# Mixture of experts with the experts sorted by token count, each loaded once, float32 weights used unsplit in column strips

### What does this kernel compute?

```python
def hier_moe(h, router_g, router_g_b, router_e, router_e_b, w_gate, w_up, w_down):
    ...
    g_logits = (xt @ router_g + router_g_b).astype(f32)
    g_prob = jax.nn.softmax(g_logits, axis=-1)
    _, g_top = lax.top_k(g_logits, 1)
    ...
    top_v, top_i = lax.top_k(e_sel, TOP_K_INNER)
    top_w = jax.nn.softmax(top_v, axis=-1) * p_group
    ...
    for gi in range(N_EXPERT_GROUPS):
        hid = jax.nn.silu(jnp.einsum('td,edf->tef', xt, w_gate[gi])) * jnp.einsum('td,edf->tef', xt, w_up[gi])
        hid = hid * gates[:, gi, :, None].astype(hid.dtype)
        out = out + jnp.einsum('tef,efd->td', hid, w_down[gi]).astype(f32)
```

### Which lines change?

The router's selections are counted per expert, and the experts are ranked by count; expert 0 is given rank 0 whatever its count. `pick` holds the row of each rank's weights, and block loads read it at run time, so each expert's three blocks are loaded once, 96 in all. Ranks 0 to 3 are dense jobs D over all 256 tokens, in two units each. Ranks 4 to 7 are jobs F with room for 128 tokens, ranks 8 to 15 four jobs B of two experts with room for 64 each, ranks 16 to 31 four jobs Q of four experts with room for 32 each. In B and Q each expert's tokens are a strip of the stationary operand's columns, and its output goes to the same strip of PSUM partitions. Weights and activations of the MoE's up and down products are float32 as they are, with no high and low parts. Each sparse job's result is scattered by itself. The blocks land in eight slots, four of the ring and four that the split parts took. From the ninth on, odd blocks are issued by ScalarE from its own instruction stream, even ones by SyncE. The order of the weights in memory is the same but for where the MoE rows lie.

```diff
+MOE_JOBS = ["D0", "Q0", "B0", "F0", "D1", "Q1", "B1", "F1", "D2", "Q2", "B2", "F2", "D3", "B3", "F3", "Q3"]
+MOE_BATCHES = "QBF"
+MOE_FIRST = {"D": (0, 1), "F": (4, 1), "B": (8, 2), "Q": (16, 4)}
+
+
+def moe_ranks(job):
+    first, n = MOE_FIRST[job[0]]
+    return [first + n * int(job[1]) + j for j in range(n)]
+
+
+MOE_UNITS = []
+for _job in MOE_JOBS:
+    MOE_UNITS += [(_job, 0), (_job, 1)] if _job[0] == "D" else [(_job, None)]
...
+def _moe_counts():
+    loads, step, n = [], {}, 0
+
+    def up(u, part):
+        nonlocal n
+        job, f = MOE_UNITS[u]
+        if not f:
+            loads.extend((job, part, j) for j in range(len(moe_ranks(job))))
+        n += 1
+        step["up", u, part] = n
+
+    def down(u):
+        nonlocal n
+        job, f = MOE_UNITS[u]
+        if not f:
+            loads.extend((job, 2, j) for j in range(len(moe_ranks(job))))
+        for half in range(2 if f is None else 1):
+            n += 1
+            step["down", u, half] = n
+
+    for u, part in ((0, 0), (0, 1), (1, 0), (1, 1)):
+        up(u, part)
+    down(0)
+    for u in range(1, len(MOE_UNITS)):
+        dense = MOE_UNITS[u][1] is not None
+        for part in range(2):
+            if u + 1 < len(MOE_UNITS):
+                up(u + 1, part)
+            if part == (0 if dense else 1):
+                down(u)
+    return loads, step, n
+
+
+MOE_LOADS, MOE_STEP, MOE_STEPS = _moe_counts()
...
+        MSLOT = [ring[:, s_, :] for s_ in range(RING)] + [under[:, BLK * s_:BLK * s_ + BLK] for s_ in range(2 * PREP)]
...
+        def expert_load(eng, engine, i, n):
+            job, part, j = MOE_LOADS[n]
+            row, r = MOE_ROW[i] + part, moe_ranks(job)[j]
+            if r:
+                row = row + nc.values_load(pick[0:1, r:r + 1], engines=[engine], min_val=0, max_val=3 * EXPERTS - 3,
+                                           skip_runtime_bounds_check_because="three times the number of an expert, one of 32")
+            s_ = n % MOE_SLOTS
+            eng.dma_start(MSLOT[s_], d["stream"][bass.ds(row, 1)].rearrange("a p n -> (a p) n")).then_inc(m_landed[s_], 16)
+
+        def strips(job):
+            n = len(moe_ranks(job))
+            return [slice(P // n * j, P // n * (j + 1)) for j in range(n)]
 
...
+            def expert_loads(i, before):
+                for n, (job, part, j) in enumerate(MOE_LOADS):
+                    if n >= MOE_SLOTS and n % 2:
+                        continue
+                    s = n % MOE_SLOTS
+                    if n >= MOE_SLOTS:
+                        sp.wait_ge(m_step, MOE_STEPS * i + moe_last(MOE_LOADS[n - MOE_SLOTS]))
+                    elif s < RING:
+                        let_go(max(m for m in range(before) if m % RING == s))
+                    else:
+                        sp.wait_ge(tile_ready["lo"], LAST_READ[("rwo", "dilo")[i]][1])
+                    if n == 3:
+                        front(sp, "dve", i, "pick")
+                    expert_load(sp, mybir.EngineType.SP, i, n)
+
...
+                def up(u, ks):
+                    job, f = MOE_UNITS[u]
+                    t = ps[:, u % 2, :]
+                    if ks[0] == 0 and u - 2 in MOE_NTH:
+                        pe.wait_ge(ev("m_pT"), len(MOE_SPARSE) * i + MOE_NTH[u - 2] + 1)
+                    for k in ks:
+                        part = k // 4
+                        if k % 4 == 0 and not f:
+                            moe_landed(pe, i, job, part)
+                        W = [moe_weights(job, part, j, 4) for j in range(len(moe_ranks(job)))]
+                        if f is None:
+                            if k == 0:
+                                pe.wait_ge(ev("m_xa"), 12 * i + 4 * moe_sparse(u)[0] + 4)
+                                pe.wait_ge(ev("m_xd"), 15 * i + 5 * moe_sparse(u)[0] + 5)
+                            b, at = moe_sparse(u)
+                            for j, a in enumerate(strips(job)):
+                                last = mm(t[a, :], XT[:, b, k, at + a.start:at + a.stop], W[j][:, k % 4, :], start=k == 0, stop=k == C - 1,
+                                          skip_group_check=True)
+                        else:
+                            for h in (0, 1):
+                                last = mm(t[:, S * h:S * h + S], W[0][:, k % 4, S * h + P * f:S * h + P * f + P], hf[:, k, :],
+                                          start=k == 0 and h == 0, stop=k == C - 1, skip_group_check=True)
+                        if k % 4 == 3:
+                            last.then_inc(m_step, 1)
+
...
+                def down(u):
+                    job, f = MOE_UNITS[u]
+                    W = [moe_weights(job, 2, j, 2) for j in range(len(moe_ranks(job)))]
+                    if f is None:
+                        pe.wait_ge(ev("m_hT"), len(MOE_SPARSE) * i + MOE_NTH[u] + 1)
+                    else:
+                        pe.wait_ge(ev("m_hid"), len(MOE_UNITS) * i + u + 1)
+                    if not f:
+                        moe_landed(pe, i, job, 2)
+                    if f is None:
                         for n in range(2):
-                            for j, (a, c) in enumerate(((0, 0), (0, 1), (1, 0))):
-                                last = mm(t[n], h[a][:, f, :], w[c][:, f, 512 * n:512 * n + 512], start=e % INNER == 0 and f == 0 and j == 0,
-                                          stop=e % INNER == INNER - 1 and f == 1 and j == 2)
-                            if e == JOBS - 1 and f == 1:
-                                last.then_inc(half_used, 1)
-                        if e < JOBS - 1:
-                            last.then_inc(half_used, 1)
-
-                def scatter(g):
+                            for ff in range(2):
+                                for j, a in enumerate(strips(job)):
+                                    last = mm(ps[a, 2 + n, :], MH[u % 2][:, ff * P + a.start:ff * P + a.stop], W[j][:, ff, 512 * n:512 * n + 512],
+                                              start=ff == 0, stop=ff == 1, skip_group_check=True)
+                            last.then_inc(m_step, 1)
+                        return
                     for c in range(C):
-                        if c % 4 == 0:
-                            m = y0 + AUX + 2 * g + c // 4
-                            pe.wait_ge(free("y", m), m // 2 + 1)
+                        o = tile("hi", HI[name] + c // 2)[:, (c % 2) * S:(c % 2 + 1) * S]
+                        last = mm(o, W[0][:, f, c * P:(c + 1) * P], MT[u % 2], start=False, stop=False, skip_group_check=True)
+                    last.then_inc(m_step, 1)
+
...
+                def gather(b):
+                    front(pe, "dve", i, f"places{b}")
+                    for k in range(C):
+                        if b == 0:
+                            wait_part(name, k)
+                        if k >= 2 and k % 2 == 0:
+                            pe.wait_ge(ev("m_xa"), 12 * i + 4 * b + k // 2)
+                        elif k >= 2:
+                            pe.wait_ge(ev("m_xd"), 15 * i + 5 * b + k // 2)
+                        for n, (tt, h) in enumerate(((0, 0), (0, 1), (1, 0), (1, 1))):
+                            last = mm(ps[:, 2 + k % 2, :], XKt[h][:, tt, k * P:(k + 1) * P], Pm[b][:, tt, :], start=n == 0, stop=n == 3)
+                        last.then_inc(ev("m_gathered"), 1)
...
+                up(0, range(0, 4))
+                front(pe, "dve", i, "sel")
+                for tt in range(2):
+                    last = nc.tensor.transpose(A[E_, tt * P:(tt + 1) * P], SEL[:, tt, :], ident)
+                last.then_inc(ev("m_front_pe"), 1)
...
+                up(0, range(6, 7))
+                front(pe, "dve", i, "perm")
+                mm(B[0:1, 128:160], amask("rows3")[E_, :], PERM[E_, :], start=True, stop=True)
+                for tt in range(2):
+                    last = mm(B[:, 160 + 32 * tt:192 + 32 * tt], MPT[E_, tt * P:(tt + 1) * P], PERM[E_, :], start=True, stop=True)
+                last.then_inc(ev("m_front_pe"), 1)
+                up(0, range(7, 8))
+                up(1, range(0, 1))
...
+                gather(0)
+                cleared(name)
+                down(0)
+                owed = None
+                for u in range(1, len(MOE_UNITS)):
+                    if u + 1 < len(MOE_UNITS):
+                        if u + 1 in MOE_BATCH_AT and MOE_BATCH_AT[u + 1]:
+                            if owed is not None:
+                                y_gone(owed)
+                            gather(MOE_BATCH_AT[u + 1])
+                        up(u + 1, range(0, 4))
+                    if u in MOE_NTH:
+                        flip(u)
+                    else:
+                        down(u)
+                    if u + 1 < len(MOE_UNITS):
+                        up(u + 1, range(4, 8))
+                    if owed is not None:
+                        scatter(owed)
+                    if u in MOE_NTH:
+                        down(u)
```

(222 more changed lines are left out.)

338 lines of the change are left out of this document (89 added, 249 removed).

### What did one profiled run look like?

One profiled execution on the slowest core, in us unless ns is written; L12 is line 12 of the kernel. 1 busy time (PEld: TensorE's weight loads), 2 busy tenths in 40 slices (PEclk: granted clock), 3 DMA queues, 4 the chain that ended last, 5 costly groups with the idle time before them and its releaser, 6 DMA issues.

```text
span 2848.8 us, 53119 instructions
## 1 busy us (share of the span) xinstructions
PE 2734.0 (96%) x22063; PEld 2412.7 (85%) x22063; DVE 2090.0 (73%) x2612; ACT 1622.6 (57%) x2240; POOL 167.8 (6%) x173
## 2 busy tenths in 40 slices
PE   7999989999999999999999999999999989999999
PEld 5877778788778999877887889999999879988998
DVE  5878866999985656589999776666666766667665
ACT  3466543888883444478888564445544434445443
POOL 0043320000000111000000000000000200000000
PEclk9999989999999999999999999999999999999999
DMA  8602123899985646189999514554455435543453
GB/s 340 230 3 77 62 76 144 324 355 354 355 339 192 237 151 234 47 301 355 356 355 351 206 68 148 180 190 148 149 189 181 161 110 177 190 154 129 163 189 121
DMA packets 82100, 576.24 MB, mean 202 GB/s; under 512 B 9570, under 2 KB 12770, under 8 KB 13026
## 3 DMA queue, kind: packets, MB, share of 16 engines
q1 hardware_dynamic: 80736, 563.47, 53.6%
q10 hardware_dynamic: 1154, 9.79, 0.8%
HBM read 568.68 MB, written 1.05 MB: 200 GB/s over the span
## 4 chain that ended last, share of the span: by engine, by line
PE 81%; DVE 12%; ACT 3%; issue 2%; DMA 1%; POOL 0%; DVEq 0%; SPq 0%; ACTq 0%; PEldq 0%
PE ps L1416 14%; PE ps L1338 13%; PE ps L1293 8%; PE ps L1437 7%; PE ps L882 5%; PE ps L883 5%; PE ps L884 5%; PE ps L1294 4%; DVE wl L2296 3%; DVE arena L2296 2%; DVE arena L2302 2%; DMA ring<-in_stream 1%; PE ps L1536 1%; DVE under L2296 1%; DVE hx L2296 1%
## 5 line engine op out<-in xcount | busy, mean ns | idle before, releaser
L2296 DVE TENSOR_TENSOR wl<-ring,wh 128x1024 fp32r<-128x1024 f32 (+1 forms) x560 | 940.7, 1700 | 356.9 <-ACT wh L1679 337.6
L1679 ACT ACTIVATE wh<-ring 128x1024 fp32r<-128x1024 f32 (+1 forms) x560 | 789.5, 1432 | 464.8 <-PE ps L1294 209.8
L1293 PE MATMUL ps<-hx,wh 128*128 128x512 f32 x1024 | 362.5, 396 | 1.3 <-DVE wl L2296 1.3
L882 PE MATMUL ps<-hx,wh 128*128 128x256 f32 x1072 | 309.1, 288 | 13.4 <-DVE hx L2296 6.9
L883 PE MATMUL ps<-hx,wl 128*128 128x256 f32 x1072 | 305.2, 285 | 0.0
L884 PE MATMUL ps<-hx,wh 128*128 128x256 f32 x1072 | 305.0, 284 | 0.0
L1679 ACT ACTIVATE arena<-ps 128x512 f32<-128x512 f32 (+3 forms) x239 | 128.3, 551 | 290.4 <-PE ps L884 154.0
L1338 PE MATMUL ps<-hidh,wh 128*128 128x256 f32 x1024 | 290.4, 284 | 1.0 <-DVE hidl L2296 1.0
L1338 PE MATMUL ps<-hidl,wh 128*128 128x256 f32 x1024 | 289.8, 283 | 0.0
L1338 PE MATMUL ps<-hidh,wl 128*128 128x256 f32 x1024 | 289.7, 283 | 0.0
L1294 PE MATMUL ps<-hx,wl 128*128 128x256 f32 x1024 | 287.1, 280 | 0.0
(11 more groups left out here) (302 smaller groups left out, 5459.5 us busy)
## 6 DMA issues: line engine op xcount, KB each, us to landing
ring<-in_stream SPq DMA_DIRECT2D x532, 1024.0 KB, 5.0
arena<-in_wcmp ACTq DMA_DIRECT2D x2, 2048.0 KB, 9.8
arena<-arena SPq DMA_DIRECT2D x48, 71.0 KB, 4.1
arena<-in_lora ACTq DMA_DIRECT2D x1, 2048.0 KB, 11.4
arena<-in_atm ACTq DMA_DIRECT2D x1, 1762.0 KB, 10.2
x<-in_xT SPq DMA_DIRECT2D x1, 1024.0 KB, 5.0
out<-x SPq DMA_DIRECT2D x1, 1024.0 KB, 3.8
arena<-in_rwm ACTq DMA_DIRECT2D x1, 736.0 KB, 13.7
```

The costliest lines, as they stand in the source:

```text
L882: mm(out, w[0], h[0], start=first, stop=False)
L1293: mm(o.rearrange("p (a s) -> p a s", a=2), w[0], hx[:, :, k, :], start=k == 0, stop=False, skip_group_check=True)
L1679: return nc.scalar.activation(out, in_, ACT.Copy)
L2296: return v.tensor_tensor(out, a, b, op)
```

### How long did it take before?

| what | before |
|---|---|
| median of three, us | 2851.22 |
| lowest to highest, us | 2846.32 to 2857.22 |
| span of the profiled execution, us | 2848.8 |
| TensorE busy | 2734.0 us, 96% |
| TensorE weight loads busy | 2412.7 us, 85% |
| VectorE busy | 2090.0 us, 73% |
| ScalarE busy | 1622.6 us, 57% |
| read from memory | 568.68 MB, mean 200 GB/s |

### What was expected?

It took the MoE as bound by DMA and TensorE at once. Ranks 14 us, 93 blocks 272, tail 8 and waits 45 gave 339 us a layer, 51 less, twice 102: about 2750 us, range 2685 to 2815.

### Did it help?

New time over old: 0.9876, so faster.

| | before | after |
|---|---|---|
| median, us | 2851.11 | 2816.49 |
| lowest to highest, us | 2846.32 to 2857.22 | 2810.8 to 2820.49 |
| span of the profiled execution, us | 2848.8 | 2818.7 |
| router's logits to the last scatter, first MoE, us | 390.3 | 375.3 |
| the same, second MoE, us | 392.0 | 370.0 |

The ratio is 0.9876 (95% interval 0.9858 to 0.9894), 35 us less. In the profiled executions the two MoE stages give 37 us, and the layers behind them take 3 us more each, so the span falls by 30. The stages run from the copy of the logits on VectorE to the end of the last scatter on TensorE, the ends of the earlier trace rows.

The account below looks back on a forecast made before the run.

Parts of the forecast that it names:

- Fewer blocks, 96 for 120: MoE weight loads: a layer takes 96 blocks after the change, not 120, or 281 us at the old rate, not 352.
- 2.93 us a block: MoE weight stream: each block of 1.049 MB takes 2.93 us at 358 GB/s.
- 272: MoE weight stream: the 93 blocks that wait for the ranks take 272 us a layer.
- TensorE's work, 277 us and 14 of front, 291: MoE layer: TensorE has some 277 us of products, gathers, scatters and flips; the ranks come 14 us after the logits.
- 0.905: Sparse MoE products: 0.905 us for 512 columns, with four strips of 32 columns side by side.
- The ranks 14 us after the logits: Start of the MoE: all blocks but three wait for the expert ranks, put at 14 us after the router's logits.
- 45 us of waits a layer: MoE layer: one allowance of 45 us, named after the uneven jobs and ScalarE's odd issues behind its own work.
- the tail: End of the MoE layer: 8 us added after the 93 blocks.
- a forecast of 339: MoE layer, logits to last scatter: the terms sum to 339 us, 51 less than before.
- The uneven jobs: MoE: Q wants 12 blocks, 35 us, for 10.9 us of TensorE; D 3 blocks for 21.7; eight slots hold 23 us.
- Bandwidth as the only cause: MoE, a follow-up theory, not in the prediction: bytes set the time; quartered blocks would give 2670 to 2690 us.
- TensorE at 1.2 GHz for most of the stage: MoE: TensorE, starved between Q's blocks, runs at 1.2 GHz; 277 us become over 450, total 2970 us; slower given 0.05.

### Why was the prediction wrong?

The forecast was 2750 us (2685 to 2815), faster, from 101 us gained. The kernel took 2816.49 us, 35 us faster (ratio 0.9876, interval 0.9858 to 0.9894), just outside the range. The direction was right and the size three times too large.

**The main cause.** In the changed kernel ScalarE issues every other expert block from its own instruction stream, behind its wait for TensorE. This was named in the forecast, but given no size of its own. A slot free at 611 us was refilled at 628 us, because ScalarE stood 19.5 us waiting for products that themselves waited for blocks. With all blocks issued by SyncE and nothing else changed, the kernel took 2745.13 us: ScalarE's part in the issuing costs 71 us, 39 us in the first MoE stage (375.3 against 336.4). With ScalarE still issuing, but ahead of its wait, it took 2764.26 us, so 52 of the 71 are lateness and not the use of two queues; the other 19 weren't told apart.

**Fewer blocks, 96 for 120 (right).** Bytes read fell by 50.4 MB, 24 blocks of 1.049 MB in each of two layers.

**2.93 us a block (mis-sized).** The forecast took the 358 GB/s of the kernel before as the limit of the stream. It was the mean of a stretch in which the rate went up and down. Windows of 5 us of the kernel before (busy of PE, PEld, DVE, ACT, POOL, clock, DMA share, GB/s):

```profile
600.00:605.00 5.00, 5.00 (x22) 3.90 (x22) 4.62 (x6) 4.37 (x8) 0.00 (x0) 1.00 1.02 421
645.00:650.00 5.00, 5.00 (x23) 4.05 (x23) 4.61 (x6) 4.94 (x9) 0.00 (x0) 1.00 1.02 364
665.00:670.00 5.00, 5.00 (x25) 4.04 (x24) 4.61 (x7) 4.52 (x6) 0.00 (x0) 1.00 0.70 249
```

Part of the loss was gaps between transfers, at a DMA share of 0.70, and part was transfers that ran more slowly with the share full; what slowed those wasn't measured. In the changed kernel two queues reach 421 GB/s over 20 us, and SyncE alone, with all blocks issued by it, 421 over 22 us, 2.49 us a block:

```profile
800.00:820.00 20.00, 12.02 (x67) 3.97 (x69) 2.84 (x6) 2.80 (x6) 0.00 (x0) 0.92 1.01 421
```

So 93 blocks need 232 us, not 272. The Trainium skill, "DMA: Bandwidth & Descriptors", section "Bandwidth", lists 425 GB/s for one core and a 16 MB transfer issued from GpSimd; the trace agrees with 421.

**TensorE's work, 277 us and 14 of front, 291 (right).** With all blocks issued by SyncE and a quarter of each moved, in one run, the first stage without TensorE's waits was 288 us. A step of four strips of 32 columns by 512 starts 0.88 us after the last here and 0.86 in the steps behind it, where the forecast had 0.905:

```profile
607.36 0.62 PE L1499 MATMUL ps<-ring,arena 128*32 128x512 f32 x1
607.36 0.63 PE L1499 MATMUL ps<-under,arena 128*32 128x512 f32 x3
...
608.24 0.59 PE L1499 MATMUL ps<-ring,arena 128*32 128x512 f32 x1
```

The Trainium skill, "TensorEngine Tiling (Array Packing)", section "Key Properties", says that tiles operate independently and can run their matmuls in parallel; these rows agree.

**The ranks 14 us after the logits (3 us less).** They were cast at 485.78 us, 11.3 us after the logits at 474.50.

**45 us of waits a layer (the step that failed).** The forecast named both causes, the uneven jobs against eight slots and ScalarE's issue behind its own work, and gave them one allowance. As it put it: "ScalarE's odd issues stand behind its own work. I allow 45 us of waits." In the forecast's own sum, ranks, blocks, tail and waits, the first stage of 375.3 us less 14 for the ranks, 8 for the tail and 232 for 93 blocks at 2.49 us leaves 121 us, where 45 were allowed. Seen from TensorE, the stage spent 87 us beyond the 288 of work: 71 in waits, 62 of them for blocks, and 16 that are left and fit the lower clock. With SyncE issuing everything the stage was 336 us, beside a forecast of 339; that near hit is luck, as the blocks were put 40 us too long and the gaps in the stream, by the same sum 82 us, 37 too short.

**The uneven jobs (named, the second cause).** A job Q wants 12 blocks for little work and a job D 3 for much, and eight slots don't bridge it. The stream stands still for 14 us of an 88 us round. With ScalarE's issue moved forward, changing only the order of a round from D, Q, B, F to D, B, F, Q took the kernel from 2764.26 to 2728.12 us; with all blocks issued by SyncE it took it from 2745.13 to 2725.41 us (by the ratios to the kernel before, 33 and 15 us). The new order with the late issue kept wasn't run, so how the two causes share the loss of the changed kernel isn't known exactly.

**Bandwidth as the only cause (excluded).** With only a quarter of each block moved from the ninth on, all products kept on partly stale weights and ScalarE's issue as it was, the kernel still took 2741.55 us; with SyncE's issue 2683.95 (one run each). A prompt issue was worth 52 to 58 us even then (52 by each run's ratio to the kernel before on its chip, 0.9606 and 0.9422). But the transfer time has a share as large as the issue's: the quarter alone took 75 us off the changed kernel, and 61 off the kernel with SyncE's issue. What is wrong is that bytes alone would account for the time. The forecast had the whole transfer in its sum, and gave the late issue no size of its own.

**TensorE at 1.2 GHz for most of the stage, the forecast's way to slower (a real effect, far smaller).** After a wait for blocks TensorE is granted 1.2 GHz for a few us. The granted clock of 620 to 640 us was 0.59, and behind the wait that ends at 619.9 us the records of the strip products start 0.85 us apart, where at 2.4 GHz it is 0.43. It costs about 16 us in the first layer, an estimate from what is left of 375.3 us without the 71 us of waits and the 288 us of work, where the forecast's way to slower had put 170. It goes with the waits: the mean clock in the first stage is 0.89 in the changed kernel with 71 us of waits, 0.94 with all blocks issued by SyncE and 44 us of waits, and 0.97 with a quarter of each block as well and 19 us of waits.

```profile
620.69 1.06 PE L1499 MATMUL ps<-under,arena 128*32 128x512 f32 x1
...
621.55 1.06 PE L1499 MATMUL ps<-under,arena 128*32 128x512 f32 x1
```

```profile
620.00:640.00 20.00, 9.00 (x40) 2.31 (x41) 0.90 (x2) 1.22 (x3) 0.00 (x0) 0.59 0.81 334
```

**Not in the sum.** Behind each MoE the next layer starts some 3 us later than it did: the stretch from the last scatter of the first MoE to the logits of the second grew from 326.6 to 329.8 us. Its first blocks are now split only after the last product of the MoE. From 861.6 to 864.2 us its matmuls start 0.21 us apart, where behind that it is 0.12. The share of each wasn't measured.

### What carries over to other kernels?

Read an engine that issues transfers as part of the ring: list what it waits for between the moment a slot is free and its issue. If that wait is for the consumer of the same ring, the delay feeds itself, and a transfer queue on an idle engine in block order is worth more than a second queue. When jobs want blocks and compute in different proportions, sum them over what the slots hold, not over the stage, and take a stream's rate as its limit only where nothing else was near full in that stretch.

### What did the runs show of the hardware?

- One issuing queue was as fast as two: 421 GB/s over 22 us with SyncE alone, 421 over 20 us with both. The Trainium skill, "Trainium Kernel Development and Optimization", section "Key Constraints", says that "issuing from several engines concurrently only saves the sequencer's issue time"; this trace agrees, and the changed kernel shows what it can cost.
- An issue is 0.34 us long on ScalarE, and two in a row start 0.83 us apart (606.90 and 607.73 us), so the 88 issues take 30 to 73 us of its stream over two layers. With the same 88 issues ahead of ScalarE's wait the kernel was 52 us faster: that much was their place in the stream.
- Two strips of 64 columns run side by side as four of 32 do: 16 records of 512 columns took 3.65 us, as 8 records of the full width do in 3.60 us.
